# Scaling by halves of the tokens in front of dense products, a moved gate tile, and a reordered merge in a two-layer hybrid kernel

## What was changed

Five things, all in order and size of work; no arithmetic is left out.

1. The first four column tiles of each layer are ordered by token half, and four tiles (not two tiles with both halves) form the group that follows the norm. The norm scales, rounds and subtracts half the tokens of all eight channel blocks, then the other half. Their weights are split first halves first.
2. The small square root that the fused norm of layer 2 needs moves from the start of ScalarE's program to behind norm 1, as exp(0.5 ln); the second part of S5's angles on VectorE moves behind norm 1 too.
3. One more gate tile (128 columns) is put between u and S5's glu (11 instead of 10, and S5 starts 24 steps after u instead of 16); attention is given 32 steps of filling instead of 40.
4. In the merges, the silu and the gating product of the next step's tiles are issued at the end of each step, y and z are loaded further ahead (layer 1 gets rooms for all four blocks of branch 0), and the plan of loads changes.
5. The last group norm of RWKV-7 is spread over seven merge steps and gets its own rooms; ScalarE loads the table for its roots and then the gates' table again.

```diff
+    def opening_tiles(self, kind, src, name, c0):
+        n = len(self.units)
+        for i in range(4):
+            self.channel_tile(kind, src, name, c0 + P * i, i)
+        self.units[n:] = sorted(self.units[n:], key=lambda u: u.n)
+        self.tiles[-1].opening = True
...
-            ahead, more = (1, 1) if t.narrow else (3, 4)
+            ahead, more = (1, 1) if t.narrow else (4, 3) if t.opening else (3, 4)
...
-        self.gate_tiles(1, "w_in", gates[0:10], (5, 6, 7))
+        self.opening_tiles("u", "h1", "w_in", 0)
+        self.gate_tiles(1, "w_in", gates[0:11], (5, 6, 7))
...
-GROUPED = [(kind, (i, n)) for kind in ("u", "sk") for i in range(2) for n in range(HALVES)]
+GROUPED = [(kind, (i, n)) for kind in ("u", "sk") for i in range(4) for n in (0,)]
...
 def act_norm(k, e, name):
...
-    for i in opening[:2]:
-        act_weights(k, e, i)
+    for half in range(2):
+        for i in opening:
+            act_weights(k, e, i, (half,))
...
-    for i in opening[2:]:
-        act_weights(k, e, i)
     if s.out is None:
-        for kk in range(KD):
-            e.wait_ge(*k.at("norm_vector", name, "scaled", kk))
-            e.activation(k.h[:, 0, kk, :], s.scaled[:, kk % 2, :], ACT.Copy).then_inc(*k.up("split_high", name, kk))
+        for n in range(HALVES):
+            for kk in range(KD):
+                e.wait_ge(*k.at("norm_vector", name, "scaled", kk, n))
+                e.activation(k.h[:, 0, kk, half_cols(n)], scaled_half(s, kk, n), ACT.Copy).then_inc(*k.up("split_high", name, kk, n))
+    if name == "norm1":
+        e.wait_ge(*k.at("fused", "squares"))
+        e.activation(k.fused_root, k.fused_root, ACT.Ln).then_inc(*k.up("fused_log"))
+        e.wait_ge(*k.at("fused_log"))
+        e.activation(k.fused_root, k.fused_root, ACT.Exp, scale=0.5).then_inc(*k.up("fused_root"))
...
 def dve_norm(k, e, name):
...
+        for n in range(HALVES):
+            e.wait_ge(*k.at("norm_scalar", name, "root", n))
+            for kk in range(KD):
+                gain = k.fused_gain[:, kk:kk + 1] if name == "norm2" else k.vec(s.gain, kk)
+                if n or kk >= 4:
+                    e.wait_ge(*k.at("split_vector", name, (kk - 4) % KD, n if kk >= 4 else n - 1))
+                e.scalar_tensor_tensor(out=scaled_half(s, kk, n), in0=s.x[:, kk, half_cols(n)], scalar=gain,
+                                       in1=s.rows[:, half_cols(n)], op0=ALU.mult, op1=ALU.mult).then_inc(
+                    *k.up("norm_vector", name, "scaled", kk, n))
+                if kk > 0:
+                    dve_split(k, e, name, kk - 1, n)
+            dve_split(k, e, name, KD - 1, n)
...
-    yield 16
+    yield 24
...
-ATTEND_STEPS = [40 * (i + 1) // len(ATTEND_ROUNDS) - 40 * i // len(ATTEND_ROUNDS) for i in range(len(ATTEND_ROUNDS))]
+ATTEND_STEPS = [32 * (i + 1) // len(ATTEND_ROUNDS) - 32 * i // len(ATTEND_ROUNDS) for i in range(len(ATTEND_ROUNDS))]
...
 def merge_steps(layer):
...
-        loads = [[(0, 0), (0, 1)], [(0, 2)], [(0, 3)], [(2, 0), (2, 1)], [(2, 2), (2, 3), (1, 0), (1, 1)], [(1, 2), (1, 3)]]
+        loads = [[(0, kk) for kk in range(4)], [(2, 0), (2, 1)], [(2, 2), (2, 3)], [], [(1, 0), (1, 1)], [(1, 2), (1, 3)]]
...
-        loads = [[(1, 0), (1, 1), (2, 0), (2, 1), (2, 2), (2, 3), (1, 2), (1, 3)], [], [], [], [(1, 4)], [(1, 5)], [(1, 6)], [],
+        loads = [[(1, 0), (1, 1), (1, 2), (1, 3), (2, 0), (2, 1), (2, 2), (2, 3)], [], [], [(1, 4)], [(1, 5)], [], [(1, 6)],
                  [(1, 7)]]
-        made = [["norm"], [(1, 0), "mean"], [(1, 1), "square"], ["affine", (1, 2)], [(1, 3)], [(2, 0)], [(2, 1)], [(2, 2)],
-                [(2, 3)], [(1, 4)], [(1, 5)], [(1, 6)], [(1, 7)]]
+        made = [[], ["mean"], [(1, 0), "centred"], [(1, 1), "square"], [(1, 2)], [(1, 3), "roots"], ["affine"], [(2, 0)], [(2, 1)],
+                [(2, 2)], [(2, 3)], [(1, 4)], [(1, 5)], [(1, 6)], [(1, 7)]]
...
 def act_merge(k, e, layer):
...
+        if "roots" in made:
+            e.preload_act_table_set(ROOTS)
             act_group_norm(k, e, NB - 1, 1)
+            e.preload_act_table_set(GATES)
...
+        for i, kk in begun[n]:
+            act_merge_begin(k, e, layer, i, kk)
         yield key
...
 def act_program(k, e):
     e.wait_ge(*k.at("vectors_in"))
     e.wait_ge(*k.at("constants"))
-    e.wait_ge(*k.at("fused", "squares"))
-    e.activation(k.fused_root, k.fused_root, ACT.Sqrt).then_inc(*k.up("fused_root"))
-    e.wait_ge(*k.at("fused_root"))
...
-    dve_s5_angles(k, e, s5)
+    angles = dve_s5_angles(k, e, s5)
+    next(angles)
     dense.run(dve_norm(k, e, "norm1"))
+    next(angles)
```

More of the change, by code:

```diff
@@ L375, in order @@
                 self.units.append(Unit("mif", (i, n), "C", [t], "h1", KD, MH * i, MH, n))
-        self.gate_tiles(1, "w_in", gates[10:17], (5, 6, 7))
+        self.gate_tiles(1, "w_in", gates[11:18], (5, 6, 7))
         self.token_tiles("tok", "h1", "w_in", G0, 256, 0)
@@ L390, in order @@
             self.channel_tile("out", "merged1", "w_out", P * i, 0, key=(1, i))
-        for i in range(4):
-            self.channel_tile("sk", "h2", "w_in_2", 512 + P * i, i)
+        self.opening_tiles("sk", "h2", "w_in_2", 512)
         for i in range(4):
@@ L613, in pe_units, with act_weights @@
         yield
-def act_weights(k, e, i):
+def act_weights(k, e, i, halves=(0, 1)):
     t = k.plan.tiles[i]
@@ L619, in act_weights @@
         e.wait_ge(*k.at("dense", k.plan.tiles[t.before].last))
-    for half in range(2):
+    for half in halves:
         e.wait_ge(*k.at(f"weights_in{t.stages[half]}", i, half))
@@ L623, in act_weights, with pool_weights @@
         e.activation(k.weights(t)[:, 0, ks, :], k.staged(t, half), ACT.Copy).then_inc(*k.up("weight_high", i, half))
-def pool_weights(k, e, i):
+def pool_weights(k, e, i, halves=(0, 1)):
     t = k.plan.tiles[i]
-    for half in range(2):
+    for half in halves:
         ks = slice(half * t.kt // 2, (half + 1) * t.kt // 2)
@@ L1064, in plan_merge_rooms @@
     k.top = b + 4 * T
-    k.src["branch12"], k.src["branch11"] = k.take_pair(4, T), k.take_pair(4, T)
+    k.src["branch12"] = k.take_pair(4, T)
+    behind = k.arena[:, k.top:k.top + 4 * T].rearrange("p (n t) -> p n t", n=4)
+    k.src["branch11"] = k.take_pair(4, T)
     total = k.take(12, BANK)
@@ L1069, in plan_merge_rooms @@
     of_h = [k.h_floats[:, T * n:T * (n + 1)] for n in range(8)]
-    s.y_in = {(0, kk): rooms[:, kk % 2, :] for kk in range(4)}
+    s.y_in = {(0, kk): (rooms, behind)[kk // 2][:, kk % 2, :] for kk in range(4)}
     s.y_in.update({(1, kk): of_h[kk] for kk in range(4)})
-    s.z_in = {(0, kk): rooms[:, 2 + kk % 2, :] for kk in range(4)}
+    s.z_in = {(0, kk): (rooms, behind)[kk // 2][:, 2 + kk % 2, :] for kk in range(4)}
     s.z_in.update({(1, kk): of_h[4 + kk] for kk in range(4)})
@@ L1202, in dve_norm, with dve_split @@
         yield norm_steps(name)
+    if s.out is None:
+        for n in range(HALVES):
[10 more added lines that the diff above has]
+            dve_split(k, e, name, KD - 1, n)
+        yield 0
+        return
     e.wait_ge(*k.at("norm_scalar", name, "root"))
     for kk in range(KD):
[L1205 to L1214, removed]
+        e.scalar_tensor_tensor(out=s.out[:, kk, :], in0=s.x[:, kk, :], scalar=k.vec(s.gain, kk), in1=s.rows, op0=ALU.mult,
+                               op1=ALU.mult).then_inc(*k.up("norm_vector", name, "scaled", kk))
     yield 0
[L1218 to L1221, removed]
+def dve_split(k, e, name, kk, n):
+    e.wait_ge(*k.at("split_high", name, kk, n))
+    e.tensor_tensor(k.h[:, 1, kk, half_cols(n)], scaled_half(k.norm[name], kk, n), k.h[:, 0, kk, half_cols(n)],
+                    ALU.subtract).then_inc(*k.up("split_vector", name, kk, n))
 def pool_norm(k, e, name):
@@ L1228, in pool_norm @@
         yield norm_steps(name)
-    for i in k.plan.splits[0] if name == "norm1" else ():
-        pool_weights(k, e, i)
+    for half in range(2):
+        for i in k.plan.splits[0] if name == "norm1" else ():
+            pool_weights(k, e, i, (half,))
     yield 0
@@ L1472, in dve_s5_angles @@
     TS(sn, sn, 2.0, None, ALU.mult, ALU.bypass)
+    yield
 def dve_s5(k, e, c):
@@ L3125, in pe_rwkv, with norm_rooms @@
     yield 0
+def norm_rooms(s, blk):
+    if blk < NB - 1:
+        return s.sq, s.mean
+    return [v.rearrange("p c i d -> p (c i d)").rearrange("p (i t) -> p i t", i=4) for v in (s.Gt, s.H)]
 def pe_group_norm(k, e, blk, part):
@@ L3138, in pe_group_norm @@
         e.wait_ge(*k.at("rw_scalar", "square", blk))
-        e.matmul(view, k.pair_ones, flat_of(s.sq), start=True, stop=True).then_inc(*k.up("rw_tensor", "square", blk))
+        e.matmul(view, k.pair_ones, flat_of(norm_rooms(s, blk)[0]), start=True, stop=True).then_inc(*k.up("rw_tensor", "square", blk))
 def act_rwkv(k, e):
@@ L3552, in merge_tiles, with merge_begun @@
     return [x for x in made if not isinstance(x, str)]
+def merge_begun(layer):
+    steps = merge_steps(layer)
+    begun = [merge_tiles(made) for loads, made, key in steps[1:]] + [[]]
```

(106 more changed lines are left out.)

38 lines of the change are left out of this document (16 added, 22 removed).

## The program it belongs to

```python
def hybrid_layer(x, norm_g, w_in, ...):
    h = rmsnorm(x, norm_g)
    proj = h @ w_in
    (u_a, z_a, q_b, k_b, v_b, i_b, f_b, z_b,
     cq_c, k_c, v_c, kidx_c, widx_c, z_c, gate_pre) = jnp.split(proj, idx, axis=-1)
    y_a = s5_mixer(u_a, ...) * jax.nn.silu(z_a)
    y_b = mlstm_mixer(q_b, k_b, v_b, i_b, f_b, ...) * jax.nn.silu(z_b)
    y_c = dsa_mixer(cq_c, k_c, v_c, kidx_c, widx_c, ...) * jax.nn.silu(z_c)
    ys = jnp.stack([y_a, y_b, y_c], axis=2)
    branch = jnp.einsum('blnw,nwd->blnd', ys, w_branch)
    gates = jax.nn.sigmoid(gate_pre.reshape(bsz, seq, N_BRANCH, D_MODEL))
    merged = jnp.sum(gates * branch, axis=2)
    return x + merged @ w_out

def hybrid_layer_2(x, norm_g, w_in, ...):
    h = rms_norm(x, norm_g)
    ...
    y_sb = stick_breaking_attention(...) * jax.nn.silu(sb_gate)
    y_ssd = rms_norm(ssd_mixer(xbc, dt_raw, ...) * jax.nn.silu(z), ssd_norm_g)
    y_rw, rw_gate = rwkv7_mixer(rw_cols, ...)   # ends in a group norm per head
    y_rw = y_rw * jax.nn.silu(rw_gate)
    merged = g_sb * (y_sb @ w_out_sb) + g_ssd * (y_ssd @ w_out_ssd) + g_rw * (y_rw @ w_out_rw)
    return x + merged @ w_o
```

## Baseline

| | us |
|---|---|
| time, median of 3 runs | 2928.03 |
| the profiled execution's own time | 2927.94 |
| its span in the trace | 2926.7 |
| TensorE matmul busy | 2745.0 (94%) |
| VectorE busy | 1480.3 (51%) |
| ScalarE busy | 1161.1 (40%) |
| GpSimd busy | 1070.6 (37%) |
| TensorE waits on GpSimd in stick-breaking attention (L2340 on L2448) | 18.2 |
| TensorE waits for the norms' splits (L561 on L1220), both layers | 16.3 |
| TensorE waits for the first squares and the last ones (L1148 on L1128) | 13.3 |

### Its profile

The page is one execution under the profiler, slowest core; times in us unless marked ns, Lnnn a source line. Parts: engine busy times, 40 slices in busy tenths (PEclk is TensorE's granted clock), DMA queues, the critical chain, the costliest instruction groups (busy, mean ns, idle before and its releaser), DMA issues.

```text
span 2926.7 us, 48287 instructions
## 1 busy us (share of the span) xinstructions
PE 2745.0 (94%) x20205; PEld 1521.5 (52%) x20438; DVE 1480.3 (51%) x2420; ACT 1161.1 (40%) x2091; POOL 1070.6 (37%) x934
## 2 busy tenths in 40 slices
PE   7999999999999989989899999899999999998997
PEld 3564555564446534436455445544444767673443
DVE  8963423316985342140677556762267455555212
ACT  4214324436874443242787322222144222325221
POOL 2313221120120148332777325776223112313661
PEclk9999999999999999999999999999999999999999
DMA  3733111120221364203000211232022112116322
GB/s 138 139 100 109 44 47 37 41 82 8 81 91 40 111 227 134 97 30 109 23 19 32 81 48 51 78 97 75 30 76 87 42 35 89 35 42 248 115 94 87
DMA packets 122458, 230.56 MB, mean 79 GB/s; under 512 B 15936, under 2 KB 37056, under 8 KB 122240
## 3 DMA queue, kind: packets, MB, share of 16 engines
q1 hardware_dynamic: 99200, 189.18, 20.3%
q10 hardware_dynamic: 23040, 38.28, 3.7%
HBM read 162.79 MB, written 63.44 MB: 77 GB/s over the span
## 4 chain that ended last, share of the span: by engine, by line
PE 55%; POOL 6%; DVE 4%; ACT 3%; issue 2%; DMA 1%; SPq 0%; POOLq 0%; DVEq 0%; ACTq 0%
PE bank L601 37%; PE bank L604 1%; PE bank L3042 1%; PE bank L3035 1%; POOL arena L2448 1%; POOL arena L632 1%; PE bank L1986 1%; PE bank L1968 1%; PE bank L2317 1%; PE bank L2569 1%; PE bank L3025 1%; POOL arena L2446 1%; PE bank L2327 1%; PE bank L561 1%; PE bank L2340 1%
## 5 line engine op out<-in xcount | busy, mean ns | idle before, releaser
L601 PE MATMUL bank<-arena 128*128 128x512 bf16 (+1 forms) x7800 | 1762.7, 382 | 59.7 <-DVE arena L853 17.2
L601 PEld LDWEIGHTS bank<-arena 128*128 128x128 bf16 (+2 forms) x8016 | 779.1, 98 | 1014.7 <-issue 70.6
L632 POOL TENSOR_TENSOR arena<-arena 128x512 bf16<-128x512 f32 (+2 forms) x364 | 493.1, 1376 | 1180.1 <-ACT arena L623 1179.6
L658 ACT ACTIVATE arena<-bank 128x512 f32<-128x512 f32 x144 | 85.2, 592 | 427.2 <-PE bank L601 410.4
L623 ACT ACTIVATE arena<-arena 128x512 bf16<-128x512 f32 (+2 forms) x364 | 204.6, 613 | 11.0 <-DMA arena<-in_dense 7.0
L604 PE MATMUL bank<-arena 128*128 128x256 bf16 (+1 forms) x1152 | 121.8, 269 | 0.0
L604 PEld LDWEIGHTS bank<-arena 128*128 128x128 bf16 x1152 | 110.4, 98 | 11.3
L853 DVE SCALAR_TENSOR_TENSOR arena<-arena,bank 128x512 f32<-128x512 f32 x80 | 54.3, 685 | 121.9 <-PE bank L601 91.9
L859 DVE TENSOR_TENSOR arena<-bank,arena 128x512 f32<-128x512 f32 x32 | 22.1, 691 | 158.5 <-PE bank L601 139.2
L883 POOL TENSOR_TENSOR arena<-arena 128x512 f32<-128x512 f32 x64 | 81.0, 1267 | 56.6 <-DVE arena L851 40.7
L1481 DVE TENSOR_TENSOR arena<-arena 128x16 f32<-128x16 f32 (+9 forms) x182 | 96.7, 531 | 6.4
(11 more groups left out here) (401 smaller groups left out, 3833.5 us busy)
## 6 DMA issues: line engine op xcount, KB each, us to landing
arena<-in_dense SPq DMA_DIRECT2D x356, 256.0 KB, 3.0
gates_first<-arena ACTq DMA_DIRECT2D x72, 256.0 KB, 2.1
arena<-gates_first SPq DMA_DIRECT2D x36, 512.0 KB, 5.1
gates_second<-arena ACTq DMA_DIRECT2D x72, 256.0 KB, 2.1
arena<-gates_second SPq DMA_DIRECT2D x36, 512.0 KB, 4.7
arena<-in_xT SPq DMA_DIRECT2D x16, 512.0 KB, 4.8
y_first<-arena SPq DMA_DIRECT2D x2, 2048.0 KB, 7.1
arena<-y_first SPq DMA_DIRECT2D x8, 512.0 KB, 7.6
```

Source lines behind the costliest of these rows:

```text
L601: op = e.matmul(out, w[:, a, own, u.m0:u.m0 + u.mw], k.operand(u.src, b, kk, u.n), start=kk + n == 0, stop=kk == u.kt - 1 and n == 2)
L632: e.tensor_tensor(w[:, 1, ks, :], k.staged(t, half), w[:, 0, ks, :], ALU.subtract).then_inc(*k.up("weight_low", i, half))
L658: e.activation(k.gate_out[:, slot, :], ps, ACT.Copy).then_inc(*done)
```

## Measured

The kernel now needs 0.59% less time.

The changed kernel takes 2912.23 us (median, 2907.47 to 2914.07) against 2928.86 us for the kernel before, run beside it. The ratio is 0.9941, 95% interval 0.9924 to 0.9958: 16.6 us faster. The forecast was 2914 us.

The account below looks back on a forecast made before the run. TensorE, busy for 94% of the span, was taken to bound the kernel, so only its waits pay; 9 + 2.5 + 7 - 3 = 15.5 us, shaded to 14, gave 2914 us, range 2904 to 2923.

Parts of the forecast that it names:

- Merges: Both merges: earlier gating and loading of y and z take out half of TensorE's 7.1 and 10.4 us idle: 7 us.
- Opening: Before the first dense product: scaling from about 25 us, dense start near 28 us instead of 36.8, 9 us earlier.
- three half operations: In the opening: a chain of three half operations, about 2.7 us, between the start of scaling and the first dense product.
- VectorE ready 1.5 us later: After the opening: VectorE ends norm and angles about 1.5 us later, covered by the gate tile's 11 us of products.
- Attention: Filling steps fall from 40 to 32; most of the moved 11 us should be gone, 3 us of new waits allowed.
- Norm of layer 2: At norm 2 TensorE waits 5.2 us for the first split; halves save about 2.5 us of it.

## Afterwards

### Why the prediction was right in its time, and wrong in most of its terms

The time was forecast at 2914 us and came out at 2912.23 us, 16.6 us below the kernel before. The cause is the reordered merge of layer 1. With the merges' part of the change alone the kernel took 2909.53 us (ratio 0.9936, 0.9919 to 0.9952), and with everything else of the change but the old merges 2928.45 us (ratio 1.0006), as long as the kernel before. By the traces the stretch from the end of attention through layer 2's first products shrinks by 15.7 us with the merges alone: 9.6 us less idle time of TensorE, and 6.1 us less busy time for the same products at a higher granted clock (0.99, before 0.97).

- **Merges, forecast 7 us for both together.** The mechanism held in merge 1: silu and gating one step ahead, and y and z loaded without waiting for a room. The trace before shows the silu waiting 6.85 us for a z that could not be loaded earlier; which of the two parts gives how much was not separated. The size was wrong. The forecast read only 1040 to 1100 us, with 7.1 us idle, and counted on half of that, but in the whole 104.2 us after attention TensorE was idle for 13.0 us, and is idle for 2.9 us in 101.9 us with the change. The forecast also priced waits alone and left out the granted clock, 0.95 in that stretch before and 1.00 after. In merge 2 the forecast failed: 10.4 us of waits for VectorE's gated sums became one wait of 9.6 us for ScalarE's logarithm. ScalarE stands in order behind weight tiles whose loads land late (waits of 4.32 and 6.25 us for them). With the logarithm one step earlier the 9.6 us went, and 9.3 us of waits for VectorE came back in their place, 4.5 us of them straight behind the same late loads, at 2914.53 us. Starting that work earlier in ScalarE's order did not help, since what follows it in the order still stood behind the loads.
- **Opening, forecast 9 us.** The first dense product came 6.2 us earlier (36.82 to 30.64 us). The forecast took three half operations for 2.7 us; they took 4.7 us (25.94 to 30.64), since GpSimd subtracts weight tiles just then (21.21 to 31.50). The forecast had itself read that two scalings take 4.34 us beside GpSimd, and did not carry this over to the halves; the rest is that scaling starts at 25.94 us and not at 25. VectorE's scaling took 1.5 us instead of 0.74, its subtraction 1.63 instead of 0.68.
- **VectorE ready 1.5 us later, forecast.** It was 7 us: the first operation behind norm and angles starts at 59.58 us instead of 52.54. VectorE starts the norm 5.3 us earlier, but needs 24.2 us for it instead of 21.3, and behind it the angles' second part takes 9.5 us (50.10 to 59.58), since six of its operations on 128x16 meet later weight subtractions and take 1.1 us instead of 0.17. The gate tile, 11 us of products moved from attention to in front of the S5 mixer, covers this as forecast, and more of it: TensorE waits 1.1 us for S5's coefficients. Without it these coefficients, not TensorE, set the next stretch. With the gate tile put back in attention TensorE waited 9.6 us for them, attention ended at 996.4 us, no earlier than before (995.8 and 990.8 us in two traces), and the kernel took 2920.4 us; that kernel also starts the SSD mixer of layer 2 a few units earlier, in a stretch that is 0.9 us longer there.
- **Attention, 3 us of new waits allowed for 11 us of moved filling.** Right in size, as far as one trace of each can tell: between S5's next products and attention's end the changed kernel takes 878.7 us (109.4 to 988.1), and 886.0 us (110.4 to 996.4) with the tile back. So attention got shorter by 7.3 of the tile's 11 us, and about 3.7 us stayed as new waits. With the wait in front of S5 the move is worth 8.3 us at attention's end in these traces; it turns the earlier opening into a few us, and these the next point takes back.
- **Norm of layer 2, forecast 2.5 us.** The wait for the first split did fall from 5.2 to 2.8 us. What was missed lies 40 us behind it: ordering four tiles by halves makes their first uses follow each other, so the splits of the next tiles are bunched on GpSimd between the additions of the next norm's squares, and TensorE, in order, waited 5.9 us for that sum (1.2 us before), and ran the sum's products at a granted clock of 0.78, 6.9 us instead of 5.3. With those splits three units later the wait went and the kernel took 2902.3 us (ratio 0.9913). With scaling by whole rows it took 2908.28 us, not to be told from the changed kernel: the halves, the headline of the change, brought nothing in sum as they stood, and 6.0 us once the splits were moved.

So a sum of 9 + 2.5 + 7 - 3 came out right by luck: a merge that was undersized by more than half covered an opening that gave almost nothing in the end. Opening, gate tile and halves together changed nothing (2928.45 us without the merges), and the bunched splits took back the larger part of what they can gain: with the splits three units later the whole is 7.2 us faster than the merges alone (2902.3 and 2909.53 us). What stays open is how the gain divides between opening, gate tile and halves: one trace with nothing changed up to the end of attention was 5.0 us shorter there than another, nearly as much as there is to divide. Why the later splits gave 4 us more than the 5.9 us of the stretch with the wait is open too.

### What to carry to other kernels

Follow an earlier start to the next consumer of every engine that it loads: the opening's 6.2 us ended at VectorE's coefficients, and the norm's 2.4 us at GpSimd's additions 40 us later. When tiles are reordered, look at what hangs on their first use (splits, loads), since these move and bunch with them. Where a late load is on an engine's way, as in merge 2, advancing one piece of the work behind it only renamed the wait. In merge 1 the loads started earlier into free rooms, and the wait for them was gone, though the rooms were not tried apart from the earlier silu. And a long wait of TensorE cost more than its length here, through the clock behind it.

### What the runs showed of the hardware

While GpSimd subtracted weight tiles, VectorE's operations on 128x16 floats took 1.08 to 1.14 us instead of 0.17, those on 128x512 up to 1.64 us instead of 0.74, and even operations with one tensor input (L1453) did so. The size of an operation hardly mattered: a tiny one costs nearly as much as the GpSimd instruction that it meets (10.29 us for eight, 1.3 us each, in a row). The Trainium skill, "SBUF — State Buffer", section "SBUF: two separate sides", says that GpSimd and some kinds of VectorE operation share one port pair, held as an exclusive lock for a whole instruction. The durations here agree with that; in which mode the operations with one input ran no trace here shows.

Two traces whose programs are alike up to the end of attention differ by 5.0 us there (995.8 and 990.8). For as many matmul records (4977 and 4976) TensorE is busy for 938.00 and 935.57 us, so 2.4 us of the difference are busy time and 2.6 us idle time.

The granted clock fell behind single waits. After TensorE had idled for 5.9 us, the twelve products of the norm's sum ran at a granted clock of 0.78 on average, the first of them at the lower of its two levels (1.22 us for one instead of 0.59), and took 6.9 us; behind a wait of 1.2 us in the kernel before, and behind none with the splits later, they ran at 1.00 and took 5.4 and 5.3 us. With the gate tile put back, S5's first 32 products behind the wait of 9.6 us ran at 0.59 and were busy for 5.87 us, against 3.58 us at 1.00 in the changed kernel.
